# Moving 36 low-half weight splits from VectorE to GpSimd in a two-block transformer kernel

## The chip, the core and the metric

The kernel runs on one core of a Trainium2 chip. The metric is device time in microseconds of one execution. Three runs of the kernel before took 1362.9, 1365.9 and 1365.97 us, median 1365.9. The engines are TensorE (PE; its weight loads are PEld), VectorE (DVE), ScalarE (ACT), GpSimd (POOL) and SyncE (SP, which issues the weight loads here).

## The reference

Float32 throughout, 256 tokens of width 1024. A first block, then a two-layer second block; cut to what matters:

```python
# first block
h = h + 0.5 * swiglu(rmsnorm(h, ffn1_norm), ...)
aq, ak, av, gq, gk, gv, glr, gog = split_cols(rmsnorm(h, mix_norm) @ w_in)
attn_o = sliding_window_attention(rope(...), rope(...), av, sinks)
gla_o  = rmsnorm(gla_chunked(gq, gk, gv, log_alpha), gla_out_norm) * silu(gog)
h = h + concatenate([attn_o, gla_o]) @ w_out
h = h + 0.5 * swiglu(rmsnorm(h, ffn2_norm), ...)
h = h + sigmoid(rmsnorm(h, ple_gate_norm) @ ple_w_gate) * rmsnorm(p @ ple_w_proj, ple_norm)
# second block, layer 0 with ab_mixer (mLSTM and gated delta rule), layer 1 with hgrn2_mixer
mix = ab_mixer(u, ...) if layer % 2 == 0 else hgrn2_mixer(u, ...)
x = x + rms_norm(mix, norm_gains[layer, 1])
x = x + rms_norm(conv_ffn(rms_norm(x, norm_gains[layer, 2]), ...), norm_gains[layer, 3])
# inside hgrn2_mixer, per chunk: decays between every pair of tokens
G = cumsum(log_f)
attn = einsum("bhld,bhlsd,bhsd->bhls", q, exp(G_l - G_s), k)      # causal
o = einsum("bhld,bhdv->bhlv", q * exp(G), state) + einsum("bhls,bhsv->bhlv", attn, v)
```

All weights and activations are float32.

## The kernel before, in words

**Weights and their splits.** All weights stream from HBM once. SyncE loads them in slots of 2048 columns by 128 partitions into a ring of six (`raw`); a slot holds two pieces of 1024 columns. The matmuls take fp32r operands, and each piece is split in two to keep the rest of its bits: ScalarE copies it to fp32r, the high half `whi` (`split_hi`, L272), and VectorE subtracts that from the raw piece, the low half `wlo` (`split_lo`, L277: inputs `raw` and `whi`, output `wlo`, all in SBUF). The activations are split likewise (`xh`, `xl`). `three` (L285 to L287) then makes three matmuls of each product. `whi` and `wlo` are rings of six pieces.

**What sets the order.** There is no scheduler: each engine's program is written out by hand, and an engine does its instructions in that order. Pieces have numbers through the whole kernel. `hi_done` counts high halves, `lo_done` low halves, `used` the pieces that TensorE is done with. ScalarE waits for `used` before it overwrites a piece six further on; the low split waits for `hi_done`, TensorE and SyncE's next load wait for `lo_done`. All other results have a counter of their engine, waited for by name (`after("...")`).

**Stages.** ffn0, the first mixer (mix0 and its output projection mix0o), ffn1, the embedding gate (ple), the mLSTM and delta stage (ab, abo), ffn2, the HGRN2 stage (hg, hgo), ffn3. The change touches the three mixers.

**HGRN2 stage** (`pe_hg`, `act_hg`, `dve_hg`, `pool_hg`; about 980 to 1150 us). Pairwise decays are made in eight levels of halving blocks, for each of two groups of four heads, so 16 levels. Per level VectorE forms exponents x in two halves (L1133, L1135), ScalarE takes the exponential (L1152), VectorE multiplies it into q and k giving l in two halves (L1145, L1147), TensorE makes the products (L1763) and VectorE puts them into the attention tile by predicated copies with the level's mask (`put`, L2221). `dve_h_levels` runs per level m: one low split, the put of level m - 2, l of level m, x of level m + 2. Between levels TensorE works one weight piece: pieces 0 to 15 of the stage (`hu(4)` on) are the v and gate projections, pieces 16 on the output weights (hgo). GpSimd clears the attention tile (L2403, L2412), makes the norm factors (`pool_h`, L315 and L318) and multiplies the gate by a gain (`gate_gain`, L2409, 128x1024).

**First mixer** (`dve_mix0` and its like; about 210 to 340 us). Projections with attention's rotary embedding (L880 to L900) between them, then attention, then gated linear attention with the same levels at half the width (x L1133/L1135, l L1145/L1147, predicated copies L1196), products at L1180, and the output projection mix0o.

**mLSTM and delta stage** (`dve_ab`; about 575 to 760 us). Convolutions (L1499, from PSUM), mLSTM, then the delta rule: masks of the triangular matrices (L1780, L1784, L1787), and six solver levels in which TensorE and VectorE alternate (L1821, L1828, L1832; L1841, L1846, L1849). The pieces are named mo (mLSTM's output gate), dg (delta's gate) and abo (output weights). GpSimd multiplies each gate by its gain (`pool_delta`, L1745), 128x1024.

## Time and profile before

| | value |
|---|---|
| median of three runs | 1365.9 us (1362.9 to 1365.97) |
| the profiled execution: its own time, its span | 1365.97 us, 1364.2 us |
| TensorE busy | 1274.5 us, 93% |
| VectorE busy | 876.2 us, 64% |
| ScalarE busy | 673.1 us, 49% |
| GpSimd busy | 97.8 us, 7% |
| low splits, L277 on VectorE | 380, 446.3 us busy |

Times of rows count from the start of the span. In rows of groups and of the order of time, a line stands for the engine's instruction at that line of the kernel, with output<-inputs by the program's names, the shape, how often, and in brackets how long the engine stood idle ahead of it and who released it. One instruction's record can overlap the next one's start by about 0.1 us, so a pitch from start to start is shorter than a record. Busy time of an engine is its work's records, whatever they wait for inside. The granted clock (PEclk) is a share of TensorE's full speed.

### The profile page before, as it was taken

The page shows a single profiled execution, that of the slowest core. Times are in us where ns is not written, and L with a number is a line of the kernel's source. Part 1 is how long each engine was busy: PE and PEld are TensorE (multiplying, and loading weights), DVE is VectorE, ACT ScalarE, POOL GpSimd, SP SyncE. Part 2 cuts the span into 40 slices and gives each one's busy share as a digit, 9 for nine tenths or more (in the row PEclk, how much of TensorE's full clock was granted, in tenths as well). Part 3 has the DMA queues.
Part 4 walks back from the last instruction along what each step waited for, and adds up shares of the span by engine and source line. Part 5 has one row for each costly group of instructions (what it writes and reads, how often), then busy time and mean ns, then how long its engine had stood idle before and what let it go on. Part 6 is the DMA issues. An engine that isn't in the chain of part 4 may idle for free.

```text
span 1364.2 us, 21344 instructions
## 1 busy us (share of the span) xinstructions
PE 1274.5 (93%) x8515; PEld 1173.6 (86%) x8515; DVE 876.2 (64%) x1163; ACT 673.1 (49%) x915; POOL 97.8 (7%) x145
## 2 busy tenths in 40 slices
PE   5999998989899999799998799999799969899998
PEld 5999997878899998689988699999698767899997
DVE  4544455697544445647767666666669797576666
ACT  5444444472544444635621555555688343555554
POOL 4000000100000000101200200000100021100000
PEclk9999999998999999979999899999799999799999
DMA  9855544304455554542311455555443224355530
GB/s 309 275 187 186 188 157 152 133 31 139 158 186 187 188 191 142 185 126 92 139 62 47 155 168 180 186 194 176 176 155 134 83 93 139 109 196 193 185 136 31
DMA packets 139418, 209.71 MB, mean 154 GB/s; under 512 B 9924, under 2 KB 101314, under 8 KB 139344
## 3 DMA queue, kind: packets, MB, share of 16 engines
q1 hardware_dynamic: 136080, 198.86, 44.0%
q0 software_dynamic: 2976, 9.23, 2.1%
q8 instruction: 52, 0.85, 0.3%
q10 hardware_dynamic: 288, 0.59, 0.1%
q14 instruction: 22, 0.18, 0.0%
HBM read 207.61 MB, written 1.05 MB: 153 GB/s over the span
## 4 chain that ended last, share of the span: by engine, by line
PE 79%; DVE 11%; ACT 5%; issue 3%; POOL 2%; DMA 1%; DVEq 0%; POOLq 0%; ACTq 0%
PE psum L285 24%; PE psum L286 24%; PE psum L287 24%; DVE wlo L277 2%; DVE arena L2221 1%; PE psum L293 1%; ACT arena L347 1%; DVE xl L308 1%; PE psum L1828 1%; DVE arena L1147 1%; DVE arena L1135 1%; PE psum L1763 1%; PE psum L1821 1%; ACT whi L272 1%; PE psum L1832 1%
## 5 line engine op out<-in xcount | busy, mean ns | idle before, releaser
L277 DVE TENSOR_TENSOR wlo<-raw,whi 128x1024 fp32r<-128x1024 f32 x380 | 446.3, 1210 | 112.2 <-ACT whi L272 111.7
L285 PE MATMUL psum<-xh,whi 128*128 128x256 f32 x1696 | 486.0, 287 | 6.5 <-DVE wlo L277 3.0
L286 PE MATMUL psum<-xl,whi 128*128 128x256 f32 x1696 | 484.3, 286 | 0.0
L287 PE MATMUL psum<-xh,wlo 128*128 128x256 f32 x1696 | 484.2, 285 | 0.0
L272 ACT ACTIVATE whi<-raw 128x1024 fp32r<-128x1024 f32 x380 | 380.1, 1042 | 125.2 <-PE psum L287 125.1
L285 PEld LDWEIGHTS psum<-xh,whi 128*128 128x128 f32 x1696 | 330.3, 195 | 9.8 <-issue 6.4
L286 PEld LDWEIGHTS psum<-xl,whi 128*128 128x128 f32 x1696 | 330.3, 195 | 1.5
L287 PEld LDWEIGHTS psum<-xh,wlo 128*128 128x128 f32 x1696 | 330.0, 195 | 0.0
L285 PE MATMUL psum<-whi,xh 128*128 128x512 f32 (+2 forms) x336 | 134.8, 401 | 17.4 <-DVE wlo L277 8.5
L285 PE MATMUL psum<-whi,hidh 128*128 128x512 f32 x360 | 140.6, 391 | 0.0
L286 PE MATMUL psum<-wlo,hidh 128*128 128x512 f32 x360 | 140.5, 390 | 0.0
L287 PE MATMUL psum<-whi,hidl 128*128 128x512 f32 x360 | 140.1, 389 | 0.0
L286 PE MATMUL psum<-wlo,xh 128*128 128x512 f32 (+2 forms) x336 | 130.7, 389 | 0.0
L287 PE MATMUL psum<-whi,xl 128*128 128x512 f32 (+2 forms) x336 | 130.6, 389 | 0.0
L671 DVE SCALAR_TENSOR_TENSOR arena<-psum,taps,arena 128x255 f32<-128x255 f32 (+1 forms) x176 | 72.7, 476 | 86.2 <-ACT arena L647 84.1
L285 PEld LDWEIGHTS psum<-whi,xh 128*128 128x128 f32 x336 | 67.8, 202 | 33.1 <-DVE xl L308 10.2
L647 ACT ACTIVATE arena<-psum,taps 128x256 f32<-128x256 f32 x88 | 42.5, 563 | 84.8 <-PE psum L287 84.8
L287 PEld LDWEIGHTS psum<-whi,hidl 128*128 128x128 f32 x360 | 67.6, 188 | 14.2
L285 PEld LDWEIGHTS psum<-whi,hidh 128*128 128x128 f32 x360 | 67.7, 188 | 13.1
L286 PEld LDWEIGHTS psum<-wlo,hidh 128*128 128x128 f32 x360 | 67.7, 188 | 12.7
L287 PEld LDWEIGHTS psum<-whi,xl 128*128 128x128 f32 x336 | 67.5, 201 | 12.9
L286 PEld LDWEIGHTS psum<-wlo,xh 128*128 128x128 f32 x336 | 68.0, 202 | 11.0
(329 smaller groups left out, 1133.6 us busy)
## 6 DMA issues: line engine op xcount, KB each, us to landing
raw<-in_ffn_w_up SPq DMA_DIRECT2D x132, 512.0 KB, 5.0
raw<-in_ffn_w_down SPq DMA_DIRECT2D x88, 512.0 KB, 4.3
raw<-in_ffn_w_gate SPq DMA_DIRECT2D x44, 512.0 KB, 4.1
raw<-in_c_w_in SPq DMA_DIRECT2D x32, 512.0 KB, 4.5
raw<-in_ab_w_in SPq DMA_DIRECT2D x28, 512.0 KB, 4.9
raw<-in_w_in SPq DMA_DIRECT2D x18, 512.0 KB, 4.2
raw<-in_w_out SPq DMA_DIRECT2D x8, 512.0 KB, 5.1
raw<-in_ple_w_gate SPq DMA_DIRECT2D x8, 512.0 KB, 4.1
```

What stands on the lines that cost most here:

```text
L272: nc.scalar.activation(hi, r, ACT.Copy).then_inc(hi_done, 1)
L277: nc.vector.tensor_tensor(lo, r, hi.bitcast(F32), ALU.subtract).then_inc(lo_done, 1)
L285: nc.tensor.matmul(pe_out, sh, mh, start=start, stop=False, skip_group_check=True)
L286: nc.tensor.matmul(pe_out, sh, ml, start=False, stop=False, skip_group_check=True)
L287: return nc.tensor.matmul(pe_out, sl, mh, start=False, stop=stop, skip_group_check=True)
L293: last = nc.tensor.transpose(bank(to, c * P, P), tile[:, t, b * BANK + c * P:b * BANK + c * P + P], ident)
L308: nc.vector.tensor_tensor(lo, src, hi.bitcast(F32), ALU.subtract).then_inc(*steps.did("dve", f"{X}.xl{t}{b}"))
L347: nc.scalar.activation(cut(nrm, t, b), src, ACT.Square, accum_out=total[:, 2 * t + b:2 * t + b + 1])\
L647: last = nc.scalar.activation(cg[:, q, j, c, :], psum[:, 4 + 2 * q + c, 256 * j:256 * j + 256], ACT.Identity, scale=tap(n, 2, f), bias=tap ...
L671: last = nc.vector.scalar_tensor_tensor(y, psum[:, 4 + 2 * q + c, 256 * j:256 * j + SEQ - lag], tap(n, k, g * 2 + (FC * j + c)), y, ALU.mu ...
L1135: nc.vector.tensor_tensor(blocks(e)[:, :, left], ref, blocks(b)[:, :, left], ALU.subtract)\
L1147: nc.vector.tensor_tensor(blocks(l)[:, :, left], blocks(k)[:, :, left], blocks(e)[:, :, left], ALU.mult)\
```

## The change

36 of the 380 low splits are taken out of VectorE's program and put into GpSimd's, by a new function `pool_split_lo` with the same subtraction. Since `lo_done` counts pieces in order, each waits until all earlier low halves are done, and VectorE waits for GpSimd's before it goes on with its own. In the first mixer these are pieces 2 and 3 of unit 3 and output pieces 0 to 3; in the delta stage mo 0 to 2, dg 0 to 2 and abo 0 to 5; in the HGRN2 stage 18 pieces, the 16 of units 4 to 7 and output pieces 0 and 1.

```diff
--- before.py
+++ after.py
@@ -275,6 +275,13 @@
             dve.wait_ge(hi_done, p + 1 + 2 * RING * i)
             r, hi, lo = piece_of(p, shape)
             nc.vector.tensor_tensor(lo, r, hi.bitcast(F32), ALU.subtract).then_inc(lo_done, 1)
+
+        def pool_split_lo(pool, p, shape=(4, 512)):
+
+            pool.wait_ge(lo_done, p)
+            pool.wait_ge(hi_done, p + 1)
+            r, hi, lo = piece_of(p, shape)
+            nc.gpsimd.tensor_tensor(lo, r, hi.bitcast(F32), ALU.subtract).then_inc(lo_done, 1)
 
         def weights(p, a, b):
             return (whi[:, p % RING, 0:a * b].rearrange("p (a b) -> p a b", a=a),
@@ -1215,7 +1222,6 @@
                     dve_g_exponents(dve, n + 2)
                 if n in (5, 6):
                     dve_turn(dve, "mix0o", n - 5, 0, n - 5)
-            out_splits(split_lo, dve, "mix0o", (0,))
             for n in range(levels - 2, levels + 1):
                 dve_g_put(dve, n)
 
@@ -1276,6 +1282,8 @@
 
         def pool_mix0(pool):
             pool_a(pool)
+            for k in (2, 3):
+                pool_split_lo(pool, piece_at("mix0", 3) + k)
             pool.wait_ge(*after("a.eT21"))
             nc.gpsimd.memset(arena[:, 7296:8320], 0.0).then_inc(*steps.did("pool", "g.at0"))
             pool.wait_ge(*after("g.sil1"))
@@ -1283,6 +1291,8 @@
             eight = sil.rearrange("p t (k d) -> p (t k) d", d=P)
             nc.gpsimd.tensor_tensor(eight, eight, spread["gla_out_norm"].unsqueeze(1).broadcast_to([P, 8, P]), ALU.mult)\
                 .then_inc(*steps.did("pool", "g.silg"))
+            for k in range(4):
+                pool_split_lo(pool, piece_at("mix0o", 0) + k, (2, D))
             pool.wait_ge(*after("g.oss"))
             pool_rstd(pool, "g.or", g_ss, 8, P, g_r)
 
@@ -1348,9 +1358,8 @@
             dve_a_rows(dve)
             dve_g_k(dve)
             dve_a_turned(dve)
-            splits(split_lo, dve, M(3), which=(2,))
             dve_g_rank(dve)
-            splits(split_lo, dve, M(3), which=(3,))
+            dve.wait_ge(lo_done, M(4))
             splits(split_lo, dve, M(4), which=(0,))
             dve_g_alpha(dve)
             splits(split_lo, dve, M(4), which=(1,))
@@ -1368,7 +1377,8 @@
                 dve_g_exponents(dve, n + 2)
             dve_a_out(dve)
             dve_g_levels(dve)
-            out_splits(split_lo, dve, "mix0o", (1, 2, 3, 4, 5))
+            dve.wait_ge(lo_done, piece_at("mix0o", 0) + 4)
+            out_splits(split_lo, dve, "mix0o", (4, 5))
             dve_g_out(dve)
             for t in range(NT):
                 dve_turn(dve, "mix0o", t, 1, 6 + t)
@@ -1733,6 +1743,8 @@
                 .then_inc(*steps.did("dve", done))
 
         def pool_delta(pool):
+            for k in range(3):
+                pool_split_lo(pool, ab_p["mo"] + k)
             for name, ss, count, r in (("m", m_ss, P, m_r), ("dk", k_ss, 1, k_r), ("dq", q_ss, 1, q_r)):
                 pool.wait_ge(*after(f"{name}.ss"))
                 pool_rstd(pool, f"{name}.rr", ss, 8, count, r)
@@ -1744,6 +1756,11 @@
                 pool.wait_ge(*after(name))
                 nc.gpsimd.tensor_tensor(by_t(a), by_t(a), g[:, at:at + 512].unsqueeze(1).broadcast_to([P, NT, 512]), ALU.mult)\
                     .then_inc(*steps.did("pool", done))
+                if name == "m.sig":
+                    for k in range(3):
+                        pool_split_lo(pool, ab_p["dg"] + k)
+            for k in range(6):
+                pool_split_lo(pool, 2 * first_slot["abo"] + k, (2, D))
             pool.wait_ge(*after("d.ss"))
             pool_rstd(pool, "d.r", d_ss, 8, P, d_r)
 
@@ -1891,7 +1908,6 @@
             nc.vector.tensor_copy(dS, bank(1)).then_inc(*steps.did("dve", "d.S"))
             for t in range(NT):
                 dve_turn(dve, "abo", t, 0, 6 + t)
-            out_splits(split_lo, dve, "abo", (2,))
             dve.wait_ge(*after("d.kSp"))
             dve.wait_ge(*after("beg"))
             nc.vector.tensor_tensor(four(u1), four(bank(2)), wide(beg), ALU.mult).then_inc(*steps.did("dve", "d.ks"))
@@ -1906,10 +1922,8 @@
             dve.wait_ge(*after("d.o1p"))
             dve.wait_ge(*after("d.qs"))
             nc.vector.tensor_tensor(m, m, bank(4), ALU.add).then_inc(*steps.did("dve", "d.o1"))
-            out_splits(split_lo, dve, "abo", (3,))
             dve.wait_ge(*after("d.osq"))
             nc.vector.tensor_reduce(d_ss, d_sq.rearrange("p (k d) -> p k d", d=P), AX_X, ALU.add).then_inc(*steps.did("dve", "d.ss"))
-            out_splits(split_lo, dve, "abo", (4,))
             dve.wait_ge(*after("d.r"))
             m4 = mix[:, :, 512:1024].rearrange("p t (k d) -> p t k d", k=4)
             nc.vector.tensor_tensor(m4, m4, spread_heads(d_r), ALU.mult).then_inc(*steps.did("dve", "d.n"))
@@ -2042,10 +2056,9 @@
             dve_m_out(dve)
             S("dv", (2, 3))
             dve_conv_rest(dve, "dq")
-            S("mo", (0, 1))
             dve_m_sums(dve)
-            S("mo", (2,))
             dve_conv_rest(dve, "dv")
+            dve.wait_ge(lo_done, ab_p["mo"] + 3)
             S("mo", (3,))
             dve_row_sums(dve, "dk", arena[:, 9216:10240], k_ss)
             dve_m_norm(dve)
@@ -2061,18 +2074,16 @@
             nc.vector.tensor_tensor(mix[:, :, 0:512], mix[:, :, 0:512], by_t(arena[:, 9216:10240]), ALU.mult)\
                 .then_inc(*steps.did("dve", "m.gate"))
             dve.wait_ge(*after("m.gate"))
-            S("dg", (0,))
             dve_delta_matrices(dve)
             dve_delta_prep(dve)
-            S("dg", (1, 2, 3))
+            dve.wait_ge(lo_done, ab_p["dg"] + 3)
+            S("dg", (3,))
             for n in range(len(SOLVE)):
                 dve_delta_level(dve, n)
-                if n in (2, 3):
-                    out_splits(split_lo, dve, "abo", (n - 2,))
             dve_delta_out(dve)
-            out_splits(split_lo, dve, "abo", (5,))
             for t in range(NT):
                 dve_turn(dve, "abo", t, 1, 6 + t)
+            dve.wait_ge(lo_done, 2 * first_slot["abo"] + 6)
             out_splits(split_lo, dve, "abo", (6, 7))
             first_pieces(split_lo, dve, "ffn2", (0, 1))
 
@@ -2232,8 +2243,6 @@
 
             for m in levels:
                 u, n = divmod(m, 8)
-                if m >= 1:
-                    split_lo(dve, hu(5) + m - 1)
                 if n >= 2:
                     dve_h_put(dve, u, n - 2)
                     ready = [f"h{u}.P{n - 2}"]
@@ -2379,17 +2388,15 @@
             S(3, (1,))
             dve_h_forget(dve, 1, between=lambda m: S(3, (2 + m,)))
             dve_h_exponents(dve, 0)
-            S(4, (0, 1))
             dve_h_exponents(dve, 1)
-            S(4, (2,))
             dve_h_levels(dve, (0,))
-            S(4, (3,))
             dve_h_decay(dve, 1)
             dve_h_levels(dve, range(1, 16), {10: dve_h_sums, 11: dve_h_out_norm, 15: dve_h_out_gate})
             for t in range(NT):
                 dve_turn(dve, "hgo", t, 0, 4 + t)
             dve_h_sums(dve, 1)
-            out_splits(split_lo, dve, "hgo", (3,))
+            dve.wait_ge(lo_done, 2 * first_slot["hgo"] + 2)
+            out_splits(split_lo, dve, "hgo", (2, 3))
             dve_h_out_norm(dve, 1)
             dve_h_out_gate(dve, 1)
             out_splits(split_lo, dve, "hgo", (4, 5))
@@ -2399,8 +2406,12 @@
             first_pieces(split_lo, dve, "ffn3", (0, 1))
 
         def pool_hg(pool, gains):
+            for n in range(2):
+                pool_split_lo(pool, hu(4) + n)
             pool.wait_ge(*after("hf1.x"))
             nc.gpsimd.memset(h_at, 0.0).then_inc(*steps.did("pool", "h0.at0"))
+            for n in range(2, 13):
+                pool_split_lo(pool, hu(4) + n)
             g = gain_of(pool, "hgh")
 
             def gate_gain(u):
@@ -2410,8 +2421,12 @@
                     .then_inc(*steps.did("pool", "hg.last" if u else "hs0.g"))
             pool.wait_ge(*after("h0.O"))
             nc.gpsimd.memset(h_at, 0.0).then_inc(*steps.did("pool", "h1.at0"))
+            pool_split_lo(pool, hu(4) + 13)
+            pool_split_lo(pool, hu(4) + 14)
             pool_h(pool, 0)
             gate_gain(0)
+            for n in range(15, 18):
+                pool_split_lo(pool, hu(4) + n)
             gate_gain(1)
             pool_h(pool, 1)
             next_gain(pool, gains)
```

VectorE in the second half of the HGRN2 levels, before. The arena rows with L1133/L1135 are x, those with L1145/L1147 l, const,psum the predicated copies, wlo<-raw,whi a split:

```order
587 L277 TENSOR_TENSOR wlo<-raw,whi 128x1024
588 L2221 COPY_PREDICATED arena<-const,psum 128x512 x2
589 L1145 TENSOR_TENSOR arena<-arena 128x128x4
590 L1147 TENSOR_TENSOR arena<-arena 128x128x4
591 L1133 TENSOR_TENSOR arena<-arena 128x512
592 L1135 TENSOR_TENSOR arena<-arena 128x512
593 L277 TENSOR_TENSOR wlo<-raw,whi 128x1024
594 L2221 COPY_PREDICATED arena<-const,psum 128x512 x2
```

The same levels of the changed kernel, whose lines stand a few numbers further (L1152/L1154 are l, L1140/L1142 x, L2232 the copies):

```order
561 L2232 COPY_PREDICATED arena<-const,psum 128x512 x2
562 L1152 TENSOR_TENSOR arena<-arena 128x128x4
563 L1154 TENSOR_TENSOR arena<-arena 128x128x4
564 L1140 TENSOR_TENSOR arena<-arena 128x512
565 L1142 TENSOR_TENSOR arena<-arena 128x512
566 L2232 COPY_PREDICATED arena<-const,psum 128x512 x2
```

The split is gone from each level. GpSimd's row of the HGRN2 stage, before: two clearings, a norm, two gain products, a norm.

```order
117 L2403 MEMSET arena 128x1024
118 L2412 MEMSET arena 128x1024
119 L315 TENSOR_SCALAR small<-small 128x8
120 L318 TENSOR_TENSOR small<-small 128x8
121 L2409 TENSOR_TENSOR arena<-arena,gain 128x1024 x2
122 L315 TENSOR_SCALAR small<-small 128x8
123 L318 TENSOR_TENSOR small<-small 128x8
```

And in the changed kernel, where L284 is the split on GpSimd:

```order
123 L284 TENSOR_TENSOR wlo<-raw,whi 128x1024 x2
124 L2412 MEMSET arena 128x1024
125 L284 TENSOR_TENSOR wlo<-raw,whi 128x1024 x11
126 L2423 MEMSET arena 128x1024
127 L284 TENSOR_TENSOR wlo<-raw,whi 128x1024 x2
128 L322 TENSOR_SCALAR small<-small 128x8
129 L325 TENSOR_TENSOR small<-small 128x8
130 L2420 TENSOR_TENSOR arena<-arena,gain 128x1024
131 L284 TENSOR_TENSOR wlo<-raw,whi 128x1024 x3
```

The 18 splits stand between its other work: 2 ahead of the first clearing, 11 behind it, 2 ahead of the norm and 3 between the gain products.

## Rows read from the trace of the kernel before

**Rows 1.** The page's chain of waits: share of the span by engine, by line.
```profile
PE 79%; DVE 11%; ACT 5%; issue 3%; POOL 2%; DMA 1%; DVEq 0%; POOLq 0%; ACTq 0%
PE psum L285 24%; PE psum L286 24%; PE psum L287 24%; DVE wlo L277 2%; DVE arena L2221 1%; PE psum L293 1%; ACT arena L347 1%; DVE xl L308 1%; PE psum L1828 1%; DVE arena L1147 1%; DVE arena L1135 1%; PE psum L1763 1%; PE psum L1821 1%; ACT whi L272 1%; PE psum L1832 1%
```

**Rows 2.** Stretches: us, busy of PE, PEld, DVE, ACT, POOL, PEclk, DMA share, GB/s.
```profile
640.00:660.00 20.00, 20.00 (x160) 20.00 (x159) 13.64 (x23) 11.38 (x14) 0.00 (x0) 0.91 0.37 125
1050.00:1070.00 20.00, 19.33 (x115) 16.04 (x114) 19.58 (x29) 9.00 (x10) 0.00 (x0) 1.00 0.29 106
```

**Rows 3.** Order of time, VectorE, one HGRN2 level: start, us, instruction [idle before].
```profile
1053.62 1.22 DVE L277 TENSOR_TENSOR wlo<-raw,whi 128x1024 fp32r<-128x1024 f32 x1
1054.76 1.37 DVE L2221 COPY_PREDICATED arena<-const,psum 128x512 f32<-128x512 uint32 x2
1056.01 0.69 DVE L1145 TENSOR_TENSOR arena<-arena 128x512 f32<-128x512 f32 x1
1056.61 0.69 DVE L1147 TENSOR_TENSOR arena<-arena 128x512 f32<-128x512 f32 x1
1057.40 0.69 DVE L1133 TENSOR_TENSOR arena<-arena 128x512 f32<-128x512 f32 x1
1058.61 1.22 DVE L277 TENSOR_TENSOR wlo<-raw,whi 128x1024 fp32r<-128x1024 f32 x1
```

**Rows 4.** Order of time, TensorE, the products of one level.
```profile
1062.43 2.02 PE L1763 MATMUL psum<-arena 128*128 128x128 f32 x16 [0.21 <-DVE arena L1147]
```

**Rows 5.** Order of time, GpSimd, its two gain products in the HGRN2 levels.
```profile
1101.45 2.87 POOL L2409 TENSOR_TENSOR arena<-arena,gain 128x1024 f32<-128x1024 f32 x1
1115.07 2.35 POOL L2409 TENSOR_TENSOR arena<-arena,gain 128x1024 f32<-128x1024 f32 x1 [10.76 <-ACT arena L2180]
```

**Rows 6.** Order of time, VectorE beside rows 5.
```profile
1102.19 2.67 DVE L1133 TENSOR_TENSOR arena<-arena 128x512 f32<-128x512 f32 x1
1115.23 2.75 DVE L1133 TENSOR_TENSOR arena<-arena 128x512 f32<-128x512 f32 x1
```

**Rows 7.** Order of time, GpSimd and VectorE in the delta stage.
```profile
681.07 2.37 POOL L1745 TENSOR_TENSOR arena<-arena,gain 128x1024 f32<-128x1024 f32 x1
681.02 2.36 DVE L1732 TENSOR_TENSOR arena<-psum,small 128x1024 f32<-128x1024 f32 x2
```

**Rows 8.** Order of time, ScalarE, a high half behind an exponential.
```profile
1054.70 1.05 ACT L272 ACTIVATE whi<-raw 128x1024 fp32r<-128x1024 f32 x1
```

**Rows 9.** Order of time around piece 11, then a wait of the stage in total (us, times, longest).
```profile
1081.46 0.79 PE L285 MATMUL psum<-whi,xh 128*128 128x512 f32 x1 [2.52 <-DVE wlo L277]
1085.91 1.02 ACT L2180 ACTIVATE arena<-psum 128x1024 f32<-128x1024 f32 x1 [12.29 <-PE psum L287]
1090.36 0.69 DVE L1145 TENSOR_TENSOR arena<-arena 128x512 f32<-128x512 f32 x1 [5.21 <-ACT arena L1152]
PE psum L285 <- DVE wlo L277: 6.7, 4, 3.3
```

**Rows 10.** Order of time, first mixer: high halves, then the first of three rotary operations.
```profile
253.75 1.99 ACT L272 ACTIVATE whi<-raw 128x1024 fp32r<-128x1024 f32 x2
255.02 0.69 DVE L896 TENSOR_TENSOR arena<-arena 128x512 f32<-128x512 f32 x1
```

**Rows 11.** First mixer's levels on VectorE, the chain's step on TensorE, the splits behind.
```profile
299.16 1.34 DVE L1196 COPY_PREDICATED arena<-const,psum 128x512 f32<-128x512 uint32 x2
301.86 1.34 DVE L1196 COPY_PREDICATED arena<-const,psum 128x512 f32<-128x512 uint32 x2
307.28 7.86 PE psum L1180 x47
316.42 5.75 DVE L277 TENSOR_TENSOR wlo<-raw,whi 128x1024 fp32r<-128x1024 f32 x5
```

**Rows 12.** Order of time, VectorE in the delta stage.
```profile
683.47 1.23 DVE L2061 TENSOR_TENSOR arena<-arena 128x1024 f32<-128x1024 f32 x1
717.95 1.22 DVE L277 TENSOR_TENSOR wlo<-raw,whi 128x1024 fp32r<-128x1024 f32 x1
```

## The prediction, made before the changed kernel had run

> **What bounds the kernel now.** I read five views, in this order. The page's chain of waits first: TensorE holds 79% of it and VectorE 11%, of which the low-half subtraction at L277 is 2 points [rows 1]. GpSimd works 97.8 us of 1364.2 by the page's first part. So the kernel is TensorE's, except in stretches where VectorE is ahead of TensorE on the chain, and the change is worth something only there. The table of stretches shows one: from 1050 to 1070 us VectorE is busy 19.58 of 20 us, GpSimd 0 [rows 2]. Then VectorE's order of time in that stretch. One level of the HGRN2 mixer is: a low-half split 1.14 us, two predicated copies from PSUM 1.25, the two halves of l 1.20, a gap of 0.2, the two halves of x 1.2. The split comes again 4.99 us later [rows 3]. TensorE waits 0.21 us per level for l [rows 4], so its own need is some 4.77 us, and VectorE leads by a hair. A VectorE without the split would need 3.85 us; TensorE would let only 0.2 us of that through per level.
>
> Last, what happens when GpSimd and VectorE work at once. GpSimd's product of 128x1024 from SBUF takes 2.35 us alone; VectorE's same-sized subtraction takes 1.2 [rows 3, 5]. Twice such a product starts in a VectorE level. At 1101.45 it takes 2.87 us, and VectorE's first x half beside it takes 2.67 instead of 0.69. At 1115.07 it takes 2.35 and the x half takes 2.75, ending when GpSimd's does plus its own time [rows 5, 6]. VectorE lost 1.98 and 2.07 us: one waits for the whole of the other. At 681.07 the same product (2.37 us) lies beside two VectorE products whose first input is in PSUM; these take their usual 1.18 each [rows 7]. So the price falls on VectorE operations with both inputs in SBUF. Every low-half split (raw, whi), every l and every x is of that kind; a predicated copy (mask in SBUF, data in PSUM) and every solver step of the delta mixer are not.
>
> The Trainium skill (SBUF — State Buffer, section "Who interferes with whom") says that a VectorE instruction with two SBUF inputs contends with a GpSimd one that reads SBUF, and that whichever comes second stands still until the first has finished. The rows agree (1.98 and 2.07 us). By the opposite view, engines that merely run side by side, the change would give rival D below.
>
> **The change.** 36 splits go from VectorE to GpSimd: 6 in the first mixer (two weight pieces, four output pieces), 12 in the delta/mLSTM stage (mo 0 to 2, dg 0 to 2, abo 0 to 5), 18 in the HGRN2 stage. VectorE sheds 36 x 1.13 = 41 us. GpSimd takes 36 x 2.36 = 85 us [rows 5, 7], through the read path that VectorE's two-input work needs. A split on GpSimd costs VectorE between 2.36 - 1.25 = 1.11 (it starts with the predicated copies) and 2.36 us (nothing but two-input work beside it), and 0 where VectorE works from PSUM or idles. That GpSimd does a subtraction to fp32r in the time of its products is not shown; bounds are its 128x1024 products, 2.35 to 2.87, and I take 2.36.
>
> *HGRN2 stage, pieces 0 to 7.* Their high halves are ready ahead of need, so GpSimd runs them nearly end to end from about 1025.4 us, when VectorE has only x, l, the log sum and scans to do, all with two SBUF inputs. Each costs 2.36 and saves 1.13: 8 x 1.23 = +9.8 us (if they all met copies, 8 x -0.02 = 0).
>
> *Pieces 8 to 12.* Here the phase is set by ScalarE: after x it does the exponential, then the next high half from 1054.70 for 1.05 us [rows 8], so GpSimd is released some 2.2 us after x ended. VectorE has then done its copies (1.25) and is in the second l; GpSimd gets in at the 0.2 us gap ahead of x, and x waits 2.36 - 0.19 = 2.17. That is the very place of both rows 5. 5 x (2.17 - 1.13) = +5.2. A level becomes 6.0 us instead of 4.99.
>
> *Piece 11's stall.* Now its split stands behind the last copies; TensorE waits 2.52 us for it, then takes from 1081.46 to 1085.9, 4.4 us, for twelve matmuls that need 2.75 elsewhere; ScalarE waits 12.29 us for their end and VectorE 5.21 for ScalarE; in all TensorE waits 6.7 us for splits in this stage [rows 9]. On GpSimd the split is done levels earlier, so 2.5 + 1.7 = -4.2 us.
>
> *Pieces 13 to 17.* 5 x (1.11 to 2.36, less 1.13) is -0.1 to +6.2. The first fall into the stretch where VectorE idles (5.21 us), so I take +1.5. GpSimd's own norm (1098.61 on) stands behind splits 13 and 14 now, some 1 to 3 us later, with VectorE's L2279 behind it; it is inside that 1.5. Stage: +12.3 us (bounds -4.3 and 8 x 1.23 + 5 x 1.23 + 6.2 - 4.2 = +18).
>
> *First mixer, pieces M3.2 and M3.3.* Their high halves end at 254.7 and 255.7 [rows 10]. VectorE is in the rotary embedding, two SBUF inputs each; the last three of these operations (255.02 to 257.07) wait 2.3 twice, and TensorE's transposes with them: +4.6. Behind that TensorE no longer waits for the split that ended at 260.6 ahead of its 260.76 start, so some 2.1 come back: +2.5 (0 to +4.7).
>
> *First mixer, output pieces 0 to 3.* High halves are ready from 297.8 on, so GpSimd holds the path 4 x 2.36 = 9.4 us in a row. A level here is 2.70 us, of which 1.25 are predicated copies [rows 11]: 9.4 x 1.25/2.70 = 4.4 are hidden, 5.0 lost. Off come up to 1.1 for the split at 309.54, part of it in TensorE's slow stretch (L1180, 7.86 us) where VectorE is not late: +4.5 (+1.5 to +8.3). The four splits that leave the block at 316.42 are worth nothing: TensorE has output piece 0 and g.O to do until 321.4 (the last two rows of [rows 11] begin that stretch).
>
> *Delta stage.* mo 0 to 2: VectorE is in the convolution then (PSUM input), TensorE busy 20.00 of 20 us [rows 2]: 0. dg 0 to 2 follow GpSimd's gain product, which ends at 683.44, so GpSimd goes on at once while L2061 (two SBUF inputs) comes at 683.47 [rows 12]: it waits 2.3, the mask product L1784 1.2, L1787 2.3, less the dg 0 split of 1.13 in between: +4.6, on the chain to the solver (0 - 1.1 if none waits, +5.7 if GpSimd keeps the path for all three). abo 0 to 5: the solver's steps all read PSUM, so nothing is held, and the splits at 717.95, 724.30 and 738.61, which stood between solver steps, go: 0.9 + 0.7 + 1.1 = -2.7. The other three lie under ScalarE's square, GpSimd's norm and TensorE's turn. Stage: +1.9.
>
> **The sum.** 12.3 + 2.5 + 4.5 + 1.9 = +21.2 us. The profiled execution took 1365.97 us (span 1364.2, the rest around it), which is the median 1365.9 within 0.1: 1387.
>
> **Order.** GpSimd works in order: splits 2 to 12 stand ahead of the clearing of the second half's tile, which waits for h0.O anyway, later than split 12; VectorE's retained splits wait for GpSimd's (dg 3 for dg 2, hgo 2 for hgo 1), which end earlier.
>
> **The rivals.**
> A, VectorE keeps the path as long as it has work in a row, and GpSimd gets in only at copies (1.11) or at the 0.2 us gap (2.17), half each: 18 x (1.64 - 1.13) - 4.2 = +5.0; first mixer +3; delta stage +1.9: 1376. For it: in both rows 5 GpSimd got in at a gap, so a fight within a row of back-to-back operations was never seen. Against: nothing.
> B, everything is held, predicated copies too, and TensorE's longer waits lower its clock as at 1081: every split costs 1.23 net: HGRN2 18 x 1.23 - 4.2 = +17.9, first mixer 4.7 + 8.3, delta +1.9: +33, 1399. Against: rows 7, where one SBUF input was not held.
> C, faster, by phase: the splits fall under copies, PSUM work and VectorE's idle time. The point from which it decides is a held time of 1.13 us per split. At 1.11 everywhere HGRN2 gives 18 x -0.02 - 4.2 = -4.6, first mixer +1.5, delta -2.7: -5.8, 1360. Against: the ScalarE phase above puts them at x.
> D, the waits of rows 5 were something else, and both engines run freely: the levels fall to TensorE's 4.77 (14 x 0.2 = -3), piece 11 -4.2, TensorE's other waits for splits 6.7 - 2.5 = -4.2, first mixer -2, delta -4: -17, 1349. Against: two rows with the same loss at the same event.
> E, the change does nothing that is seen, since the stages' ends are TensorE's anyway: 1366. Against: VectorE busy 19.58 of 20 [rows 2].
>
> **How the numbers follow.** Forecast 0.45 (own range 1381 to 1393), A 0.22, B 0.13, C 0.10, D 0.05, E 0.05. 0.3% is 4.1 us, about what a measurement of this kernel tells from no change: faster is below 1361.8, slower above 1370. Faster: D and over half of C, 0.11. Same: the rest of C and E, 0.09. Slower 0.80. The range that leaves out D, C and little of B is 1364 to 1401.
>
> **What would show it.** Right: GpSimd splits of about 2.36 us, longer records where they wait; VectorE's L1140/L1142 and L1152/L1154 (x and l) with a mean well over 0.69, many at 2 to 3 us, while the predicated copies keep 0.67; a level of about 6 us; TensorE not waiting for piece 11. VectorE's busy time would then not fall by 41 us but stay or rise, since the held time counts as busy. In the solver, nothing changed but the splits gone. Wrong: x and l at 0.69 beside running GpSimd splits (D); held times mostly near 1.1 (C); predicated copies or PSUM products at 2 us (B); GpSimd splits with records of 4 us and more while VectorE flows (A). If the time lies within 4 us of before, the held time was about the 1.13 that was saved.

## The result, and the profile after

The changed kernel is slower. Four paired runs of each gave 1392.27 us (1388.4 to 1392.57) against 1365.43 us (1362.9 to 1365.97): ratio 1.0184, 95% interval [1.0167, 1.0202], or +26.8 us between the medians. The forecast was 1387 and "slower" with 0.80; its own range ended at 1393, so the median lies just inside.

The page of the changed kernel, its busy times and its chain (to be read against [rows 1] and the table of before), and two groups of its fifth part: the splits on GpSimd, and those that VectorE kept.

```profile
PE 1276.7 (92%) x8515; PEld 1175.0 (85%) x8515; DVE 886.7 (64%) x1127; ACT 674.7 (49%) x915; POOL 189.3 (14%) x181
PE 77%; DVE 12%; ACT 5%; issue 3%; POOL 2%; DMA 1%; DVEq 0%; POOLq 0%; ACTq 0%
L284 POOL TENSOR_TENSOR wlo<-raw,whi 128x1024 fp32r<-128x1024 f32 x36 | 93.6, 2601 | 112.6 <-DVE wlo L277 73.9
L277 DVE TENSOR_TENSOR wlo<-raw,whi 128x1024 fp32r<-128x1024 f32 x344 | 403.1, 1210 | 113.1 <-ACT whi L272 112.7
```

VectorE gave away 36 splits, 43 us of records (446.3 to 403.1), and is busy 10.5 us longer than before (876.2 to 886.7). So its other instructions carry 53.7 us more. GpSimd's splits have a mean of 2.60 us against the 2.36 of its products alone: part of their records is waiting too.

Where along the span the time went is read from marks that both kernels have. The first GpSimd instruction of each stage's norm (L413, L406 before) is one. In the changed kernel, start and duration:

```profile
207.11 0.18 POOL L413 TENSOR_SCALAR small<-small 128x1 f32<-128x1 f32 x1 [181.43 <-ACT arena L354]
976.66 0.19 POOL L413 TENSOR_SCALAR small<-small 128x1 f32<-128x1 f32 x1 [188.33 <-ACT arena L354]
1171.09 0.47 POOL L413 TENSOR_SCALAR small<-small 128x1 f32<-128x1 f32 x1 [9.51 <-ACT arena L354]
```

| from mark to mark | before | after | difference | forecast |
|---|---|---|---|---|
| first mixer | 207.38 to 338.69 | 207.11 to 347.89 | +9.5 | +7.0 |
| ffn1 and embedding gate | to 573.26 | to 582.92 | +0.5 | 0 |
| delta stage | to 761.32 | to 771.98 | +1.0 | +1.9 |
| ffn2 | to 966.42 | to 976.66 | -0.4 | 0 |
| HGRN2 stage | to 1149.93 | to 1171.09 | +10.9 | +12.3 |
| whole span | 1364.2 | 1384.8 | +20.6 | +21.2 |

The other two marks of the changed kernel are at 347.89 and 771.98 us. Such a difference between two profiles is good to some 3 us and no better, because a stage doesn't have the same length in every profile even where nothing in it was changed:

| stage, us, in the profiles of before and of the runs below whose edit lies elsewhere | longest | between | shortest |
|---|---|---|---|
| first mixer | 131.3 (before, e5, e8, e11) | 129.8 to 129.9 (e6, e7, e9) | 128.5 to 128.7 (e2, e3, e4, e10) |
| delta stage | 188.0 to 188.1 (before, e3, e5, e8, e11) | 185.4 (e6, e7) | 185.1 (e1) |
| HGRN2 stage | 184.5 (e1) | 183.5 to 183.7 (before, e4) | 181.9 (e2) |

In the first mixer the granted clock accounts for it: from 310 to 320 us it is 0.50 before, 0.65 in e6 and 0.75 in e3, with the same instructions. So +1.0 for the delta stage says only that it changed little.

The stretch of the changed kernel (columns as in [rows 2]) in which TensorE was busy 19.33 us before and VectorE 19.58:

```profile
1050.00:1070.00 20.00, 12.51 (x50) 10.44 (x51) 19.76 (x13) 12.72 (x13) 15.34 (x6) 0.74 0.45 158
```

VectorE has as much to do by the record, 19.76 of 20 us, but with 13 instructions where it had 29. GpSimd is in its splits 15.34 us. TensorE does 50 matmuls for 115, and its granted clock is 0.74 where it was 1.00.

The order of time, VectorE, in the burst of released splits, then one level further on, and GpSimd beside it (the answer to [rows 3]):

```profile
1056.37 2.65 DVE L1152 TENSOR_TENSOR arena<-arena 128x512 f32<-128x512 f32 x1
1058.94 2.83 DVE L1154 TENSOR_TENSOR arena<-arena 128x512 f32<-128x512 f32 x1
1061.88 2.65 DVE L1140 TENSOR_TENSOR arena<-arena 128x512 f32<-128x512 f32 x1
...
1073.08 2.67 DVE L1140 TENSOR_TENSOR arena<-arena 128x512 f32<-128x512 f32 x1
1075.67 0.68 DVE L1142 TENSOR_TENSOR arena<-arena 128x512 f32<-128x512 f32 x1
1076.27 1.39 DVE L2232 COPY_PREDICATED arena<-const,psum 128x512 f32<-128x512 uint32 x2
1077.53 0.69 DVE L1152 TENSOR_TENSOR arena<-arena 128x512 f32<-128x512 f32 x1
1078.92 2.66 DVE L1140 TENSOR_TENSOR arena<-arena 128x512 f32<-128x512 f32 x1
```

```profile
1055.76 8.22 POOL L284 TENSOR_TENSOR wlo<-raw,whi 128x1024 fp32r<-128x1024 f32 x3 [0.55 <-ACT whi L272]
1072.71 2.48 POOL L284 TENSOR_TENSOR wlo<-raw,whi 128x1024 fp32r<-128x1024 f32 x1 [2.74 <-ACT whi L272]
1078.54 2.50 POOL L284 TENSOR_TENSOR wlo<-raw,whi 128x1024 fp32r<-128x1024 f32 x1 [3.34 <-ACT whi L272]
```

From 1055.76 three splits run end to end, and three VectorE halves of 0.69 us come out at 2.65, 2.83 and 2.65. At 1072.71 and 1078.54 the split has begun just ahead of x, and x takes 2.67 and 2.66. From one to the next is 5.84 us; the forecast level was 6.0, the level of before 4.99. TensorE's waits (total, times, longest), the first line before, 1030 to 1140 us, the others in the changed kernel, 1035 to 1165 us:

```profile
PE psum L1763 <- DVE arena L1147: 8.0, 7, 5.0
PE psum L1780 <- DVE arena L1154: 17.1, 11, 5.5
PE psum L292 <- POOL wlo L284: 5.6, 3, 2.8
```

TensorE now waits 9.1 us longer for l. For splits it waits 5.6 us where it waited 6.7 [rows 9], but no longer at piece 11: GpSimd's splits are late twice before the first pair of copies (0.75 and 1.97 us) and once between 1115 and 1135 us (2.8).

### The profile page after: what moved, and what is told of

It reads as the page before. It is cut to its first block, busy times and chain, and to the rows that moved or that the text cites. A ratio compares the mean times of both kernels' runs of the same rounds, so it can differ in the third digit from the quotient of the medians.

```text
span 1384.8 us, 21385 instructions
## 1 busy us (share of the span) xinstructions
PE 1276.7 (92%) x8515; PEld 1175.0 (85%) x8515; DVE 886.7 (64%) x1127; ACT 674.7 (49%) x915; POOL 189.3 (14%) x181
## 4 chain that ended last, share of the span: by engine, by line
PE 77%; DVE 12%; ACT 5%; issue 3%; POOL 2%; DMA 1%; DVEq 0%; POOLq 0%; ACTq 0%
PE psum L292 23%; PE psum L293 23%; PE psum L294 23%; DVE arena L1142 1%; DVE arena L1154 1%; PE psum L300 1%; DVE arena L2232 1%; DVE arena L1152 1%; ACT arena L354 1%; PE psum L1838 1%; PE psum L1845 1%; DVE xl L315 1%; PE psum L1849 1%; ACT arena L381 1%; POOL small L420 1%
## 5 line engine op out<-in xcount | busy, mean ns | idle before, releaser
L277 DVE TENSOR_TENSOR wlo<-raw,whi 128x1024 fp32r<-128x1024 f32 x344 | 403.1, 1210 | 113.1 <-ACT whi L272 112.7
L293 PE MATMUL psum<-wlo,xh 128*128 128x512 f32 (+2 forms) x336 | 129.9, 386 | 0.0
L413 POOL TENSOR_SCALAR small<-small 128x1 f32<-128x1 f32 x24 | 5.9, 246 | 820.8 <-ACT arena L354 820.5
L284 POOL TENSOR_TENSOR wlo<-raw,whi 128x1024 fp32r<-128x1024 f32 x36 | 93.6, 2601 | 112.6 <-DVE wlo L277 73.9
L292 PEld LDWEIGHTS psum<-whi,xh 128*128 128x128 f32 x336 | 67.3, 200 | 29.6 <-DVE xl L315 10.2
L292 PEld LDWEIGHTS psum<-whi,hidh 128*128 128x128 f32 x360 | 67.7, 188 | 13.1
```

Of the source, the lines that this page charges most:

```text
L277: nc.vector.tensor_tensor(lo, r, hi.bitcast(F32), ALU.subtract).then_inc(lo_done, 1)
L284: nc.gpsimd.tensor_tensor(lo, r, hi.bitcast(F32), ALU.subtract).then_inc(lo_done, 1)
L292: nc.tensor.matmul(pe_out, sh, mh, start=start, stop=False, skip_group_check=True)
L293: nc.tensor.matmul(pe_out, sh, ml, start=False, stop=False, skip_group_check=True)
```

## The experiments

All kernels below are the kernel before with one edit, and all have the function `pool_split_lo` of the change, used or not. The cuts of code are shortened. A stage's length is taken from mark to mark as above.

### Each stage alone

e1 has only the six splits of the first mixer moved, e2 only the twelve of the delta stage, e3 only the eighteen of the HGRN2 stage. Each is the change's own hunks for that stage, and nothing else; for e3:

```diff
-                if m >= 1:
-                    split_lo(dve, hu(5) + m - 1)
+            for n in range(2, 13):                 # in pool_hg, and 2 ahead, 5 behind
+                pool_split_lo(pool, hu(4) + n)
```

> Only the first mixer's six splits go to GpSimd. In the trace of the full change this stage ends 9.5 us later than before. Theory (GpSimd's split and VectorE's two-input SBUF work exclude each other): +9 us, 1374 to 1376, with the same held records (rotary operations at 2.7 to 2.9 us, four x halves at about 2.5) and nothing later changed. Rival (the loss is handed back by later stages or comes from all stages together): +3 or less.

> Only the delta stage's twelve splits go to GpSimd. Theory: dg 0 to 2 cost some 4.6 us ahead of the solver, abo 0 to 5 give 2.7 to 3.5 back: +1 to +2 us, 1366 to 1368. Rival (what costs is any GpSimd work beside VectorE, PSUM work too): +5 or more, since nine splits lie beside the solver and the convolution.

> Only the HGRN2 stage's 18 splits go to GpSimd. Theory: +11 to +13 us, 1376 to 1379; with the two runs before it adds up to the whole change (+21 to +27). Rival (a share of the loss is a slower TensorE clock after the longer waits, which shows only when all three stages are disturbed): the three sum to 21 at most, and the rest is missing.

| | median us (before beside it) | ratio, 95% | its stage, profile |
|---|---|---|---|
| e1, first mixer | 1375.11 (1365.02) | 1.0088 [1.0069, 1.0108] | 140.8 against 131.3: +9.5 |
| e2, delta stage | 1366.49 (1365.02) | 1.0014 [1.0005, 1.0023] | 189.2 against 188.1: +1.1 |
| e3, HGRN2 stage | 1375.19 (1365.02) | 1.0079 [1.0063, 1.0096] | 194.7 against 183.5: +11.2 |

The medians give each stage its price without the marks: +10.1, +1.5 and +10.2 us (e3 was expected at +11 at least). They add up to 21.7 us and the ratios to 1.81%, or 24.7 us; the whole has 26.8 us and 1.84%. An interaction of the three stages doesn't show beyond that spread, and one of some 2 to 5 us isn't excluded.

### Is it the reading? A product added, then a fill

e7 takes nothing away from VectorE. It adds six GpSimd products whose output nobody uses, one in each of six levels, released when l is done. e8 puts three fills of the same tile in each of these places: GpSimd is at least as busy and writes, but reads no tile.

```diff
+            for n in range(2, 8):
+                pool.wait_ge(*after(f"h0.l{n}"))
e7: +                nc.gpsimd.tensor_tensor(hidl[...], h[:, 0, :], h[:, 1, :], ALU.mult)
e8: +                for m in range(3): nc.gpsimd.memset(hidl[...], 0.0)
```

> Kernel before with six added GpSimd products of 128x1024 that read two SBUF tensors and write a tile that nobody uses in this stage, one in each of levels 2 to 7 of the first half, released by the end of l. Nothing is taken from VectorE. Theory (exclusion at SBUF reads): each holds x for 2.0 to 2.2 us, x at about 2.7 in those six levels: +12 to +13 us, 1378. Rival (what made x long was the handing over of data or semaphores between the engines): 0, since no instruction waits for these products.

> The same six places, but GpSimd fills the tile with zeros three times (3 x 0.95 = 2.9 us, no SBUF read) instead of a product. Theory (it is the reading side that is exclusive for two-input operations): x stays at 0.69 and the time within 1 us of before, 1366. Rival (any GpSimd access to SBUF holds VectorE): 2 us or more per level, +12.

e7: 1378.17 us, ratio 1.0099 [1.0084, 1.0115], +13.2 us. e8: 1364.15 us, 0.9994 [0.9985, 1.0003]. Six reading products cost 2.19 us each; six times three fills, 2.98 us for each three, cost nothing. In order of time, e7, GpSimd and VectorE at one of the six places, then the group of x's first halves in that stretch (six of seven are held); below it the same of e8:

```profile
1058.99 2.36 POOL L2415 TENSOR_TENSOR hidl<-h 128x1024 fp32r<-128x1024 f32 x1 [4.79 <-DVE arena L1154]
1059.02 2.88 DVE L1140 TENSOR_TENSOR arena<-arena 128x512 f32<-128x512 f32 x1
L1140 DVE TENSOR_TENSOR arena<-arena 128x512 f32<-128x512 f32 x7 | 18.0, 2571 | 0.7
```

```profile
1057.34 2.98 POOL L2416 MEMSET hidl<- 128x1024 f32 x3 [2.03 <-DVE arena L1154]
L1140 DVE TENSOR_TENSOR arena<-arena 128x512 f32<-128x512 f32 x7 | 4.9, 693 | 0.7
```

2571 against 693 ns for the same VectorE instruction, at the same places, with nothing that waits for GpSimd's output. What differs is that GpSimd's product reads two tiles and its fills none. So the price is not for a semaphore, not for work taken over, nor for GpSimd being busy or writing. (A fill and a product differ in more than their reads; that the reads are it rests on this pair together with [rows 7], where VectorE reads PSUM and isn't held.)

### Is it the phase? The same splits, released by x

e5 moves 13 of the 18 HGRN2 splits (pieces 5 to 17; the others stay on VectorE), and each waits until x of its level is done, so that it begins with the predicated copies.

```diff
+            def gated(p):
+                pool.wait_ge(*after(f"h{(p - 2) // 8}.x{(p - 2) % 8}"))
+                pool_split_lo(pool, hu(4) + p)
```

> In the HGRN2 stage 13 splits (pieces 5 to 17) go to GpSimd, each released by the end of x, so that it starts with VectorE's predicated copies and not in its two-input work; pieces 0 to 4 stay on VectorE. Theory: of the 2.36 us of a split 1.25 lie under the copies, l is held 1.1 to 1.2 us, so a level costs what it did; piece 11 no longer stalls TensorE: -4 us, 1361 to 1364. Rival (the price of a split on GpSimd does not depend on its phase, 2.0 to 2.4 us): 13 x 1.0 - 4 = +9 us. Rival (copies are held too): l and copies both long, +12.

1360.83 us, ratio 0.9967 [0.9955, 0.9979]: -4.2 us, where e3, the move without the wait, costs +10.2. One level of e5, GpSimd, then VectorE:

```profile
1060.20 2.39 POOL L284 TENSOR_TENSOR wlo<-raw,whi 128x1024 fp32r<-128x1024 f32 x1 [2.63 <-DVE arena L1142]
1060.04 1.39 DVE L2228 COPY_PREDICATED arena<-const,psum 128x512 f32<-128x512 uint32 x2
1061.32 1.83 DVE L1152 TENSOR_TENSOR arena<-arena 128x512 f32<-128x512 f32 x1
1063.86 0.70 DVE L1140 TENSOR_TENSOR arena<-arena 128x512 f32<-128x512 f32 x1
```

The copies keep their 1.39 us beside the split, which began with them; only l's first half is held, to 1.83 us, 1.14 more than 0.69. That is what the split cost on VectorE (1.13), so a level is as long as before (5.03 us from copies to copies, 4.99), and the -4.2 us is something else. The two runs differ in more than the wait: e3 also moves pieces 0 to 4. By the 2.0 us that a split held in that part (worked out below), these five are worth 5 x (2.0 - 1.13), some +4 of the +10.2 us. That is an estimate; no run moves them alone. The rest, from about +6 to -4 us, is the phase.

### Piece 11 alone

e6 uses no GpSimd. VectorE makes piece 11's split earlier, ahead of the last three pairs of the first group's predicated copies instead of behind them.

```diff
-                if m >= 1:
+                if m >= 1 and m != 8:
                     split_lo(dve, hu(5) + m - 1)
+                    if u == 0:                      # ahead of the last puts of the first group
+                        split_lo(dve, hu(5) + 7)
```

> Kernel before with one line moved: VectorE makes piece 11's low half ahead of the last three predicated copies of the first half instead of behind them; GpSimd does nothing new. Theory (the -4.2 us that the forecast gave to piece 11 is the place of the split, not GpSimd): -3 to -4 us, 1361.5 to 1363. Rival (TensorE's idle time there is slack): 0.

1360.81 us, ratio 0.9971 [0.9961, 0.9982]: -4.2 us, as e5. VectorE in order of time, e6:

```profile
1070.59 1.22 DVE L277 TENSOR_TENSOR wlo<-raw,whi 128x1024 fp32r<-128x1024 f32 x1
1076.03 1.35 DVE L2228 COPY_PREDICATED arena<-const,psum 128x512 f32<-128x512 uint32 x2 [1.49 <-PE psum L1770]
1083.21 0.69 DVE L1152 TENSOR_TENSOR arena<-arena 128x512 f32<-128x512 f32 x1 [2.12 <-ACT arena L1159]
```

From the last copies' start to the l that waits for ScalarE are 7.2 us; before they were 11.4 (1078.98 to 1090.36 [rows 9]). Some of that is the split itself, which now stands ahead; the gain of the whole is the -4.2 us. One line in another place brings as much as 13 moved splits bring in e5.

### The solver's splits alone

e4 moves only abo 0 to 5, of the twelve in the delta stage.

```diff
+            for k in range(6):
+                pool_split_lo(pool, 2 * first_slot["abo"] + k, (2, D))
```

> Only the six splits of the delta stage's output weights (abo 0 to 5) go to GpSimd; mo and dg stay on VectorE. The solver's steps beside them read PSUM. Theory: no record of VectorE is longer than before, the splits between solver steps are gone: -2.7 us, 1362 to 1364. Rival (GpSimd work costs VectorE whatever it does): +3 us or more. Rival (the stage ends with TensorE anyway): 0.

1361.29 us, ratio 0.9975 [0.9965, 0.9984]: -3.7 us, 1 us more than expected. The stage is 184.5 us against 188.1, but untouched it was 185.1 in one profile, so the marks can't size it. The best pair is e9 (below) with e6, whose granted clock runs alike through this stage: 183.4 against 185.4, -2.0. GpSimd makes four splits in a row beside the solver, and the solver's VectorE steps (one input in PSUM, seven or eight of each) keep their 0.69 us:

```profile
723.90 9.68 POOL L284 TENSOR_TENSOR wlo<-raw,whi 128x1024 fp32r<-128x1024 f32 x4 [3.46 <-ACT whi L272]
L1855 DVE TENSOR_TENSOR arena<-arena,psum 128x512 f32<-128x512 f32 x8 | 5.5, 689 | 4.8 <-PE psum L1837 4.8
L1850 DVE TENSOR_TENSOR arena<-psum,const 128x512 f32<-128x512 f32 x7 | 4.8, 692 | 2.3 <-PE psum L1830 2.3
```

Here the four splits take 2.42 us each: with no two-input VectorE work beside them they are near the 2.36 of GpSimd's products alone. The subtraction costs GpSimd what a product does, which the prediction had to assume.

### Both gains together

e9 is e5 with e4, e10 is e6 with e4.

> The 13 HGRN2 splits of the gated kernel on GpSimd together with abo 0 to 5. Theory: the gated splits gain nothing over the one that matters (piece 11), so this is equal to the kernel with piece 11 early and abo on GpSimd, within 1 us: 1357. Rival (13 splits less on VectorE leave room that shows once the delta stage is shorter): 2 us or more faster than that kernel.

> Piece 11's low half earlier on VectorE together with abo 0 to 5 on GpSimd. The two gains lie in different stages. Theory: they add, -3.7 and -4.2 are -7.9 us, 1357. Rival (one gain is given back by the stage behind): -4 to -5 us.

e9: 1358.04 us, ratio 0.9953 [0.9939, 0.9966]. e10: 1358.49 us, 0.9956 [0.9942, 0.9970]. Both are faster than either kernel of this document. Against the 1364.64 us beside them that is -6.6 and -6.1 us, where the two parts alone sum to -7.9. In the profile of e10 the HGRN2 stage is 179.4 us, as in e5 and e6 alone (179.3 and 179.4), so that gain is there whole. The intervals are some 3.7 us wide, so whether 1 to 2 us are lost between the parts can't be told. e9 and e10 are 0.45 us apart: the 12 other gated splits bring nothing that shows over piece 11, as expected.

### A VectorE operation with one input, beside fills

In the changed kernel an operation was held that the prediction had not counted: VectorE's sum and maximum (or difference) with scalars per partition (`tensor_scalar`), one tile read from SBUF, one written. It takes 0.41 us alone. The changed kernel, order of time, VectorE and GpSimd:

```profile
1035.50 4.99 POOL L284 TENSOR_TENSOR wlo<-raw,whi 128x1024 fp32r<-128x1024 f32 x2 [46.43 <-DVE wlo L277]
1035.65 2.51 DVE L2156 TENSOR_SCALAR arena<-arena,small 128x256 f32<-128x256 f32 x1
1038.08 0.47 DVE L2157 SCALAR_TENSOR_TENSOR arena<-arena,small,psum 128x256 f32<-128x256 f32 x1
1038.47 2.16 DVE L2155 TENSOR_SCALAR arena<-arena,small 128x256 f32<-128x256 f32 x1
```

e11 is the kernel before with three fills beside the second group of these operations.

```diff
+            pool.wait_ge(*after("hf1.ls"))
+            for m in range(3): nc.gpsimd.memset(hidl[...], 0.0)
```

> Kernel before with three added GpSimd fills of 128x1024 (0.95 us each, no SBUF read), released when VectorE begins the HGRN2 stage's second group of scalar operations L2144 and L2145 (float32, one SBUF tensor in, SBUF out). In the changed kernel two of these took 2.51 and 2.16 us instead of 0.41 beside GpSimd's splits, which I had not expected of one-input work. Theory 1 (it is the read side, as for two-input work): 0.41 beside the fills. Theory 2 (these operations also use the write side that GpSimd uses): the ones beside a fill take up to 0.95 longer, or the fills do. L2146, with an input in PSUM, stays at 0.47 in both.

One execution, 1366.29 us; it is read for its durations. e11, GpSimd, then VectorE:

```profile
1021.02 3.00 POOL L2413 MEMSET hidl<- 128x1024 f32 x3 [42.17 <-DVE arena L2142]
1022.14 0.99 DVE L2151 TENSOR_SCALAR arena<-arena,small 128x256 f32<-128x256 f32 x1
1023.05 1.12 DVE L2152 TENSOR_SCALAR arena<-arena,small 128x256 f32<-128x256 f32 x1
1024.09 0.46 DVE L2153 SCALAR_TENSOR_TENSOR arena<-arena,small,psum 128x256 f32<-128x256 f32 x1
1024.48 0.40 DVE L2151 TENSOR_SCALAR arena<-arena,small 128x256 f32<-128x256 f32 x1
```

The two inside the fills take 0.99 and 1.12, the next of the same line, behind them, 0.40. So this kind waits even for GpSimd's writes, which the two-input halves of e8 did not. The Trainium skill (SBUF — State Buffer, section "Who interferes with whom") parts them in the same way: a VectorE instruction with two SBUF inputs contends with GpSimd's reads and not its writes, while one in a mode that uses two ports, which a `tensor_scalar` or a copy can enter, contends with GpSimd whatever it does. The durations agree in what is held: the fills hold this kind and not the other. That this product runs in such a mode isn't shown: it takes 0.41 us at 128x256, and a two-input half of that size takes 0.42 in the first mixer's levels, so no higher speed is seen.

## Why the prediction was right, and where its steps missed

**What bounds it, and the mechanism: as forecast.** One of the two engines waits for the whole of the other when both read two tiles from SBUF. x and l: 2.65 to 2.88 us for 0.69, as [rows 5, 6] had it. Copies with a mask in SBUF and data in PSUM: 735 ns mean against 730 before. Solver steps: 0.69. e7 and e8 isolate it. VectorE's busy time rose, as the prediction said it would stay or rise. The sum came out nearer than its terms: +21.2 forecast and +20.6 in the profile, from terms that missed by up to 2.7 us to either side, and with +26.8 between the medians. That closeness is luck; the direction and the size of some 20 us are not.

**The HGRN2 stage (+12.3; was +10.9).** The marks here are predicated copies, of which a group of four heads has eight pairs. The stage starts 10.24 us later in the changed kernel, which is taken off below. The first and the eighth pair of the kernel before; then the same of the changed one, and the l that answers to the one at 1090.36 [rows 9]:

```profile
1049.75 1.39 DVE L2221 COPY_PREDICATED arena<-const,psum 128x512 f32<-128x512 uint32 x2
1078.98 1.33 DVE L2221 COPY_PREDICATED arena<-const,psum 128x512 f32<-128x512 uint32 x2 [2.59 <-PE psum L1763]
```

```profile
1070.44 1.37 DVE L2232 COPY_PREDICATED arena<-const,psum 128x512 f32<-128x512 uint32 x2
1102.90 1.35 DVE L2232 COPY_PREDICATED arena<-const,psum 128x512 f32<-128x512 uint32 x2 [3.17 <-PE psum L1780]
1110.08 0.69 DVE L1152 TENSOR_TENSOR arena<-arena 128x512 f32<-128x512 f32 x1 [3.26 <-ACT arena L1159]
```

To set the forecast beside these marks, its terms are dealt out by what stands between them: a GpSimd split holds 2.36 (pieces 0 to 7) or 2.17 (8 to 12), a VectorE split that is gone gives 1.13. The splits that are gone are counted in the kernel before: 20 splits stand between the stage's start and 1049.75, of which 13 are left, and 4 more until 1078.98, of which none.

| from mark to mark | GpSimd splits, VectorE splits gone | forecast | measured |
|---|---|---|---|
| stage's start to first pair | 9, 7 | 8 x 2.36 + 2.17 - 7 x 1.13 = +13.1 | 1070.44 - 1049.75 - 10.24 = +10.4 |
| to the eighth pair | 4, 4 | 4 x 2.17 - 4 x 1.13 = +4.2 | 32.46 - 29.23 = +3.2 |
| to the l behind ScalarE | 0, 2 | -4.2 - 2 x 1.13 = -6.5 | 7.18 - 11.38 = -4.2 |
| to the stage's end | 5, 5 | +1.5 | 61.01 - 59.57 = +1.4 |

*Pieces 0 to 7* were mis-sized: nine splits held (10.4 + 7 x 1.13) / 9 = 2.0 us each in effect, not 2.3. They did not run end to end (GpSimd was released for the fourth only at 1049.16), and how much of their 2.4 us fell under other work or into slack of the path was not separated. *Pieces 8 to 12* came 0.9 us below the forecast and less regularly, (3.2 + 4.5) / 4 = 1.9 held each for 2.17: two met x (1073.08, 1078.92), two ran in a row from 1085.90 and met copies and l. *Piece 11's stall* gave its -4.2 and e6 shows the cause, its split's place and not its engine; but the forecast took off 1.13 twice more for the splits of pieces 11 and 12, which lie inside that stall and were gone with it. The misses, -2.7, -0.9 and +2.3, nearly cancel, which is luck. *Pieces 13 to 17* came as forecast (+1.4 for +1.5), by a number that the prediction chose within -0.1 to +6.2.

**First mixer, rotary (+2.5; was +3.8): mis-sized.** The operations take 2.86 and 2.71 us (254.72, 257.61), held 2.2 and 2.0. From the stage's mark the last ends 4.2 us later than before, against the forecast +4.6. Of this 2.1 were to come back, since TensorE no longer waits for the split behind the transposes. It doesn't wait there, but its granted clock is 0.55 from 261.1 to 263.8, behind a wait of 4.89 us, where the same transposes ran at 1.00 before; its next weight matmul comes 3.3 us late, not 2.5. When the levels begin (VectorE's copy at 294.40 before, 297.93 now) it is +3.8.

**First mixer, levels (+4.5; was +5.7): this term was mis-sized too.** The forecast let 4.4 of the 9.4 us hide under predicated copies, since copies fill that share of a level. None did. The changed kernel's VectorE, the four held halves:

```profile
302.03 2.46 DVE L1140 TENSOR_TENSOR arena<-arena 128x256 f32<-128x256 f32 x1
304.41 2.55 DVE L1142 TENSOR_TENSOR arena<-arena 128x256 f32<-128x256 f32 x1
308.89 2.47 DVE L1140 TENSOR_TENSOR arena<-arena 128x256 f32<-128x256 f32 x1
313.95 2.58 DVE L1142 TENSOR_TENSOR arena<-arena 128x256 f32<-128x256 f32 x1
```

At half width these take 0.42 us, so 8.4 us are held where 5.0 were forecast: GpSimd's splits started just ahead of x, and were not spread over a level by the shares of its work. Of the 8.4 us, +5.7 are left at the stage's end, 9.5 - 3.8. The part of the levels is also where the unchanged stage differs most between profiles: from that copy to GpSimd's norm of the output (325.42 before) it is 31.0 us before, 28.7 in e3 and 36.7 in the changed kernel. So the levels' price is +5.7 to +8.0 us, by which profile stands beside it; the forecast was below both.

**Delta stage (+1.9; was +1.0).** L2074 took 3.35 us and L1804 3.25 (forecast: held 2.3 each; it was 2.1 and 2.0), L1801 held 0.85 for 1.2. Held 5.0, less the split of 1.13. What mo and dg cost together is e2 less e4, which differ by them alone: 1366.49 - 1361.29 = +5.2 us, and +4.6 between the stages of their profiles (189.2, 184.5), for the forecast +4.6. The abo part was forecast at -2.7 and is -3.7 by e4's median. The stage is +1.5 by e2's median, for +1.9.

**Rival A** falls as a rule: VectorE does not keep the reads while it has work in a row. L1154 at 1058.94 follows L1152 with no gap and takes 2.83; so at 1088.78 (2.84) and 1110.69 (2.88). But once it did, for two halves of x, and GpSimd's split took 1.3 us more:

```profile
1042.33 3.68 POOL L284 TENSOR_TENSOR wlo<-raw,whi 128x1024 fp32r<-128x1024 f32 x1
1042.47 0.68 DVE L1140 TENSOR_TENSOR arena<-arena 128x512 f32<-128x512 f32 x1
1043.08 0.68 DVE L1142 TENSOR_TENSOR arena<-arena 128x512 f32<-128x512 f32 x1
```

What decides between the two cases is open. **B** falls by the copies and the solver; the lower clock that it also named is there (0.74 for 1.00 above), but what it costs wasn't isolated. **D** and **E** fall by the time. **C** holds once the phase is made so: its price of 1.11 us per split is e5's 1.14, and its deciding point of 1.13 us is where e5's levels stand. Left free, most splits met x or l, as forecast.

**The time beyond the profile.** The spans differ by 20.6 us, the medians of the paired runs by 26.8. Twenty-three executions of the changed kernel are on record: 14 lie between 1387.1 and 1390.3 us (granted clock 0.956 to 0.958), and 9 between 1392.1 and 1393.8 (0.952 to 0.955). Their median is 1390.0, +24.5. The profiled one, with a span of 1384.8 and a clock of 0.960, lies just below the shortest of the first group (1385.1); no profile shows the second, so where its 4 to 5 us lie is open. The kernel before has 0.962 to 0.967 in its executions. So the granted clock is lower in the changed kernel, and lowest where the time is longest. That TensorE's longer waits are the cause is argued and not shown; the forecast's sum left the clock out.

## What to carry to other kernels

Work moved to GpSimd isn't free when both engines read two SBUF tiles: VectorE loses some 2.0 to 2.2 us to be rid of 1.13. It pays beside work that reads PSUM (e4, -3.7 us for six splits) and breaks even under copies (e5). Before moving work, look for the one instance on the path: its place in the order was worth as much as thirteen moves (e6, -4.2 us). And choose where GpSimd is released: beside the levels, splits released by ScalarE's high halves held x and l for their whole time, and splits released by the end of x cost no more than they saved (e3, e5). Last, compare a stage between two profiles only as closely as unchanged stages agree, here 3 us, and take the rest from medians.

## What the runs showed of the hardware

- GpSimd gets its turn between two VectorE instructions that follow without a gap (2.83 to 2.88 us for the second), if not every time (3.68 us for GpSimd's own at 1042.33).
- A float32 VectorE operation with scalars per partition, SBUF to SBUF, waits for GpSimd's splits (2.51 for 0.41 us) and for its fills (0.99 and 1.12); the form with a third operand in PSUM doesn't (0.47, 0.46).
- Three fills by GpSimd, 2.98 us together, cost two-input VectorE work nothing (693 ns). Its reading product costs it 2.19 us a time, the same in the record (2.88 for 0.69) and in the execution's time (13.2 / 6).
- The same instructions of a stage took up to 3 us more or less from one profile to the next: the first mixer was 131.3 us with a granted clock of 0.50 from 310 to 320 us, and 128.7 with 0.75.
